# Four mixer steps beside each weight granule of FFN1, in place of two or three

## The edit

On PE, ACT and DVE all granules of this stretch get four steps. The two tables get the entries for that. PE's part is shown whole; ACT and DVE have the same four calls.

```
-CUTS = {(4, 2): ((0, 1), (2, 3)), (4, 3): ((0,), (1, 2), (3,)), (2, 2): ((0,), (1,)), (2, 3): ((0,), (), (1,))}
-KCUT = {1: (7,), 2: (3, 7), 3: (2, 5, 7)}
+CUTS = {(4, 4): ((0,), (1,), (2,), (3,)), (4, 2): ((0, 1), (2, 3)), (4, 3): ((0,), (1, 2), (3,)), (2, 2): ((0,), (1,)), (2, 3): ((0,), (), (1,))}
+KCUT = {1: (7,), 2: (3, 7), 3: (2, 5, 7), 4: (1, 3, 5, 7)}
...
             job[0] = mixer(0)
-            up(ha, 2, 3)
-            dn(0, 3)
-            ffn(0, ha, 1, 3, 2)
-            ffn(0, ha, 3, 4, 3, 3)
+            up(ha, 2, 4)
+            dn(0, 4)
+            ffn(0, ha, 1, 4, 4, 4)
             finish()
...
-            up(4, 6, 3)
+            up(4, 6, 4)
             staged(dve, 0)
-            dn(0, 3, oT)
-            ffn(1, 3, 2, oT)
-            ffn(3, 4, 3, oT, 3)
+            dn(0, 4, oT)
+            ffn(1, 4, 4, oT, 4)
             finish()
```

## The program it belongs to

```
x = x + 0.5 * norm(FFN1(norm(x)))              # silu(h @ w_gate) * (h @ w_up) @ w_down, D_FF = 2816
h = norm(x) @ w_in
a = gated_delta(h[A])                          # 4 heads x 128, short conv, chunked delta rule
b = dilated_window_attention(h[B])             # 8 heads x 64, three (window, dilation) branches
x = x + norm(concat(a, b) @ w_out)
x = x + norm(memory_attention(norm(x), norm(mem)))
x = x + 0.5 * norm(FFN2(norm(x)))
```

## Baseline

| what | value |
|---|---|
| median of 3 runs | 2438.59 us (2438.3 to 2438.65) |
| span of the profiled execution | 2436.9 us |
| PE busy | 2404.0 us, 99% of the span, 13824 instructions |
| PE weight loads busy | 1993.6 us, 82% |
| DVE busy | 1244.3 us, 51% |
| ACT busy | 972.0 us, 40% |
| POOL busy | 445.0 us, 18% |
| DMA | 293.18 MB, mean 120 GB/s |
| PE in the chain that ended last | 97% |

### Profiler output for the unedited kernel

The page is one execution under the profiler, slowest core; times in us unless marked ns, Lnnn a source line. Parts: engine busy times, 40 slices in busy tenths (PEclk is TensorE's granted clock), DMA queues, the critical chain, the costliest instruction groups (busy, mean ns, idle before and its releaser), DMA issues.

```text
span 2436.9 us, 34155 instructions
## 1 busy us (share of the span) xinstructions
PE 2404.0 (99%) x13824; PEld 1993.6 (82%) x13824; DVE 1244.3 (51%) x2076; ACT 972.0 (40%) x1567; POOL 445.0 (18%) x605
## 2 busy tenths in 40 slices
PE   8999999999999999999999999999999999999997
PEld 7888888888878888888888777888888888888886
DVE  5453333673555544468845575445463536433334
ACT  5332222532333334645434343587253434222222
POOL 1442000201222221122112342341020012100001
PEclk9999999999999999999999999999999999999999
DMA  6653333535322235344344342664343244533331
GB/s 217 193 160 123 97 102 95 156 87 164 105 70 70 70 107 147 111 162 132 87 120 140 99 127 63 162 152 110 119 149 94 87 147 164 168 99 97 95 95 69
DMA packets 333531, 293.18 MB, mean 120 GB/s; under 512 B 14528, under 2 KB 272832, under 8 KB 332864
## 3 DMA queue, kind: packets, MB, share of 16 engines
q1 hardware_dynamic: 297856, 204.56, 28.1%
q0 software_dynamic: 34336, 86.18, 11.5%
q10 hardware_dynamic: 1184, 0.27, 0.1%
HBM read 257.34 MB, written 33.62 MB: 119 GB/s over the span
## 4 chain that ended last, share of the span: by engine, by line
PE 97%; DVE 1%; ACT 1%; POOL 0%; issue 0%; DMA 0%; SPq 0%; DVEq 0%; ACTq 0%; POOLq 0%
PE acc L1075 18%; PE acc L1077 18%; PE acc L1076 18%; PE acc L1104 10%; PE acc L1106 10%; PE acc L1105 10%; PE side L1344 2%; PE side L1159 1%; PE side L1402 1%; PE side L1325 1%; PE side L1251 1%; PE side L1239 1%; PE side L1268 1%; PE side L1305 0%; PE side L1172 0%
## 5 line engine op out<-in xcount | busy, mean ns | idle before, releaser
L2061 DVE TENSOR_TENSOR w_lo<-w_raw,w_hi 128x1024 fp32r<-128x1024 f32 x384 | 477.3, 1243 | 526.9 <-ACT w_hi L1579 525.1
L1579 ACT ACTIVATE w_hi<-w_raw 128x1024 fp32r<-128x1024 f32 x384 | 405.7, 1056 | 545.6 <-PE acc L1106 306.6
L1075 PE MATMUL acc<-ha_hi,w_hi 128*128 128x512 f32 (+1 forms) x960 | 381.2, 397 | 0.0
L1075 PE MATMUL acc<-hb_hi,w_hi 128*128 128x512 f32 x960 | 374.1, 390 | 0.0
L1077 PE MATMUL acc<-hb_hi,w_lo 128*128 128x512 f32 x960 | 373.9, 390 | 0.0
L1076 PE MATMUL acc<-hb_lo,w_hi 128*128 128x512 f32 x960 | 373.9, 390 | 0.0
L1077 PE MATMUL acc<-ha_hi,w_lo 128*128 128x512 f32 (+1 forms) x960 | 369.0, 384 | 0.0
L1076 PE MATMUL acc<-ha_lo,w_hi 128*128 128x512 f32 (+1 forms) x960 | 368.2, 384 | 0.0
L1104 PE MATMUL acc<-w_hi,act_hi 128*128 128x512 f32 x688 | 274.3, 399 | 0.0
L1106 PE MATMUL acc<-w_lo,act_hi 128*128 128x512 f32 x688 | 268.7, 391 | 0.0
L1105 PE MATMUL acc<-w_hi,act_lo 128*128 128x512 f32 x688 | 268.5, 390 | 0.0
(11 more groups left out here) (405 smaller groups left out, 3363.6 us busy)
## 6 DMA issues: line engine op xcount, KB each, us to landing
w_raw<-in_ffn_w_gate SPq DMA_DIRECT2D x88, 512.0 KB, 3.7
w_raw<-in_ffn_w_up SPq DMA_DIRECT2D x88, 512.0 KB, 3.7
w_raw<-in_ffn_w_down SPq DMA_DIRECT2D x88, 512.0 KB, 3.6
w_raw<-in_w_in SPq DMA_DIRECT2D x56, 512.0 KB, 3.8
x_dram<-xbuf POOLq DMA_DIRECT2D x24, 512.0 KB, 3.0
xbuf<-x_dram POOLq DMA_DIRECT2D x24, 512.0 KB, 5.9
w_raw<-in_w_out SPq DMA_DIRECT2D x16, 512.0 KB, 3.6
w_raw<-in_mem_wq SPq DMA_DIRECT2D x16, 512.0 KB, 3.7
```

Of the source, the lines that this page charges most:

```text
L1075: pe.matmul(out, hi[:, k, 0:m], xh[:, k, 0:n], start=(k == 0), stop=False)
L1579: act.activation(w_hi[:, j % RING, :], w_raw[:, j % RING, :], ACT.Copy).then_inc(w_hi_ok, 1)
L2061: dve.tensor_tensor(w_lo[:, j % RING, :], w_raw[:, j % RING, :], w_hi[:, j % RING, :].bitcast(F32), ALU.subtract).then_inc(w_lo_ok, 1)
```

## Forecast, written ahead of the run

PE's own work was taken to bound the stretch, so ending the mixer early gains 0. Waits of 15 + 5.4 + 0.8 = 21.2 us, added to the span of 2436.9 and 1.7 around it, gave 2460 us; range 2446 to 2480.

## Timing with the edit

Slower: a run takes 0.78% more time than it did.

| | before | after |
|---|---|---|
| median of the runs beside each other | 2438.45 us (2438.26 to 2438.65, 4 runs) | 2457.48 us (2456.04 to 2459.0, 4 runs) |
| ratio, 95% interval | | 1.0078, 1.0064 to 1.0093 |
| span of the profiled execution | 2436.9 us | 2457.3 us |
| mean granted clock | 0.998 | 0.996 |
| first FFN1 product to first product of the output projection | 433.5 us | 453.2 us |

What follows compares the result with a forecast made beforehand.

Steps and rivals of the forecast that it cites:

- Terms 1 to 3: In the four chunks, PE waits for DVE at T's transpose, at U and at the levels: 15 us with the added sixth.
- added sixth: Added to the chunks' bare 13 us for late steps delaying the next and varying w_lo, partly POOL contention: 3.75 us per chunk.
- arrears behind `T_first`: Term 2: DVE still owes earlier work when PE needs U in step 6; 0.3 us in chunks 0 and 2, 1.3 in 1 and 3.
- levels: Term 3: at weight changes within a chunk's levels, DVE's copy of T comes 0 to 0.7 us late; 0.5 per chunk.
- pile-up rival: Rival (c): lateness is carried on through the stretch, with any clock fall to 1.2 GHz; 45 us, 2484, chance 0.10.
- Term 4: Attention: two gate places at 0.9 us, two up places at 0.8, six rows-part granules at 0.3; 5.4 us.
- term 6: Attention loads: PE's first attention step and v's use come sooner after POOL's issue; costed 0, and 3 us if late.
- Term 5: Mixer's start: DVE's chain making g has 24 products between its PE ends in place of thirty; 0.8 us.
- (a): Milder rival: each chunk costs 1.75 us as at three per granule, attention nothing; 7 us, 2446, chance 0.12.
- (c): The pile-up rival: DVE is late at each of the 33 weight changes; 45 us, 2484, chance 0.10.
- (b): Rival: not slower, since every answer comes within 1.4 us plus the next step's length; price 0, 2438.6, chance 0.05.
- (d): Rival: faster, if late first products behind steps are a matter of the stage; up to 5 us back, chance 0.01.

Runs made afterwards that it cites:

- v ahead: The changed kernel with POOL issuing the first load of v before the q and k of the second head; 2456.27 us, ratio 1.0074.
- attention alone: The kernel before up to the up part of the third block, then four steps per granule, so only attention stands dense; 2442.46 us, ratio 1.0015.
- three steps: Three mixer steps beside every granule of the stretch, against the kernel before; 2440.21 us, ratio 1.0008.
- order: The changed kernel with DVE making w_lo and act_lo behind the first step's instructions in granules with four steps; 2453.39 us, ratio 1.0057.
- fill: The changed kernel with seven extra products of 512 columns ahead of the two steps where PE had waited 1.60 and 1.59 us; 2455.86 us, ratio 1.0069.
- spread: The changed kernel with the copy that spreads g for the next chunk issued in step 12 in place of step 4; 2451.6 us, ratio 1.005.
- order on before: The kernel before with DVE making w_lo and act_lo behind the first step in all granules with three steps; 2443.1 us, ratio 1.0014.

## Looking back

### Why the prediction was right, by its steps

**Where the loss is.** PE's work bounds the stretch, ending the mixer early gains nothing, and the part behind it only shifts: right. The last hb_lo starts at 944.82 and lasts 2.29, and the output projection starts at 1081.96; 945 and 1083 were forecast. The forecast for the whole was 2460.0 with 21.2 us of loss, measured were 2457.48 and 19.6 in the stretch.

**Terms 1 to 3, 15 us.** Measured 14.1 in the places of the steps. By term, from the places' differences: the head of each chunk up to T's transpose costs 2.1, 1.2, 2.0 and 0.9, in sum 6.1 (forecast 7.6 for the wait alone, ahead of the added sixth); the wait at 651.40 is 1.61 where 1.9 or 3.0 was worked out, since DVE needs no time from step 2 to `T_first` other than what stands in its queue. (Steps 1 and 2 have sixteen matmuls each and not eight; the 1.7 us for each was right.) The arrears behind `T_first` cost 0.0, 1.7, 0.0 and 1.8 (3.6; forecast 3.2, and the distinction of chunks 0 and 2 from 1 and 3 came out). In chunk 3 it reaches PE through ACT: DVE reaches `prod` only at 796.32, ACT's queue has `act_hi` ahead of the copy of A times U, and L1268 waits 1.77. That ACT could pass on DVE's arrears was not in my sum. The levels cost 1.1 in chunk 0 and 1.7 in chunk 2, 2.8 in all, for 2.0 forecast; DVE's instructions beside POOL were longer by 1.1 and 1.9 there, where the term had 0.7 at most.

**The added sixth.** The bare sum was 12.8; taking the clock's 1.2 us in the places of steps at levels out of the 14.1, the waits cost 12.5 to 12.9. So the bare sum was right and the sixth, added for steps that make one another late, was not needed for what it was added for: behind a late level the next place is as before to 0.02 us, or 0.09 behind the longest wait, the clock's drops aside, and only steps 2 and 3 of a chunk are late one behind the other. That 14.1 stands against 15 all the same was luck: two drops of the clock cost 2.9 us in all, 1.2 of it in these places, and the profile with v ahead has none at either of the two places. The forecast had put the clock only into the pile-up rival and had argued against it with the earlier trace rows, where it stayed 1.00. That was a wrong reading: rows with no drop behind waits of up to 1.4 us don't exclude one.

The Trainium skill (GPSIMD Engine Reference, Key points) was drawn on for a share of that sixth. The traces agree that it happens: 2.00 and 1.76 for 1.22 and 0.68 beside POOL. The Trainium skill names DVE instructions with two SBUF inputs, which these have, or in a 2-port mode. `prod`, with one of its inputs in PSUM, takes 0.69 at 751.09 with POOL beside it, as it does alone. The spread of g, a copy with one input, is stretched, to 1.50 from 0.42, and no run here shows in which mode it works.

**Term 4, 5.4 us.** The sum is near (4.4) and its parts are not. Measured were 1.9 for the v load, which belongs to term 6, and 2.5 for the rest. The two gate granules cost 1.05 and 1.03 (1.8 forecast), but through another queue: the wait is for DVE's scaling, not for ACT's copy. ACT's table load and Silu delay `w_hi`, DVE's `w_lo` stands idle for it (1.56 us at 913.71, 2.63 at 934.60), and DVE's answer to the step is queued behind `w_lo`. Each engine was costed by its own work, and the order between `w_hi`, `w_lo` and the answer was left out. Of the 1.6 for up granules there is 0.3, at 925.13, and all other places of attention, this one with them, come to 0.4 together, in place of the 2.0 for the rows part. With attention alone at four steps there is a wait of 2.2 for ACT (L1325), so it hangs on which unit meets which granule.

**Term 6, 0 us.** Wrong: 1.6 in the list of waits, 1.9 at its place. The term counted the distance for PE from POOL's issue and gave the landing no duration of its own; its price if late was put at 3. Term 5, 0.8 us, measured 0.4.

**Marks.** The lines named for waits came out, except L1325. The sum of the waits, 13.1, is below the 15 to 30 that was named: the list misses about 0.2 at each wait and all that the slower clock takes. One thing that was to make the prediction wrong did appear, a lower clock. The wait for v is near another: named was one for a weight or an x load. The two were worth 2.9 + 1.9 = 4.8 us of the 19.6, and terms that were too large made room for them. So the place of the loss and its main cause were foreseen; that the total is within 3 us is in part luck.

**Rivals.** (a), chunks as at three per granule and nothing in attention, falls with the threshold: three per granule costs these chunks up to 0.9, four costs 2.9 to 4.5. (c) had lateness carried on from change to change: it isn't, 86 of 114 places are unchanged. (b), no loss, and (d), a gain, are out by the time itself.

### What to carry to other kernels

When steps on several engines are interleaved into a stream on the bottleneck, put the longest chain of answers beside the work between two steps, with everything that the answering engine has ahead of it in its queue; the loss starts at the density where that no longer fits, and is then steep (1.3 us at three steps, 19.6 at four). Take that queue's durations as they are with the other engines at work. Before making a schedule denser, look for answers that stand in the chain without being wanted soon, as the spread of g did. Check too that loads which were early enough still are.

### What the hardware showed that I had not expected

**A short still of PE can have a drop of its clock behind it.** Waits of 1.60 and 1.59 us, in a stream that was otherwise dense, were followed by 3 us of products at 0.42 us apart in place of 0.23, at a cost of 1.4 and 1.5 us. Leaving out the first and the last 30 us of each program, the thirteen profiles have 15 drops, and each stands 0.7 to 2.4 us behind the end of a wait of PE of 1.3 us or more; none stands elsewhere. But there are 51 such waits, and 36 of them have no drop. The same wait can be of either kind: the one of 1.8 in chunk 3 is in all eight profiles with four steps in the chunks and was followed by a drop in three (v ahead, order, fill), and the wait of 1.3 us near 1600 in the second half's attention, which all these kernels have, in five of the thirteen (three steps, attention alone, spread, order on before, fill). So a still goes ahead of every drop seen here, and what decides whether one follows is open; I didn't try it. Each drop would move a run by about 1.5 us, which is the order of the spread between runs of one kernel (2437.98 to 2440.52 for the kernel before); that this is the reason for the spread is argued, not shown. The Trainium skill (TensorE: Matmul & The Clock Gate, A second HAM failure mode) describes short idle times between groups of matmuls that come often enough for the clock to go to and fro. The traces agree in so far as short waits have drops behind them; here they are single waits, with one drop for each at most.

**DVE's instructions take up to 2.6 times as long beside POOL's**: 0.68 to 1.76 us for one `act_lo`, in the very place where PE waits for DVE. It is read from the overlap with POOL's row at 751.34 and from the short durations at 647.48 and 648.61, where POOL is busy for 0.57 of 4 us; no run took POOL's work away.
